# Routing in two three-group rankings, a reordered first expert, and a last expert finished in slot order

### What is the reference?

```python
x = x + g1 * mix                                   # mixing: a 1024x1024 product, gated, added
h2 = rmsnorm(x, norm2) * (1.0 + sc2) + sh2
# expert_choice_ffn(h2): 16 experts; context and latent rows are routed apart
aff = softmax(h2 @ w_router)                       # (rows, 16)
top_w, top_idx = lax.top_k(swapaxes(aff, 1, 2), cap)   # cap = 2 * rows / 16: 128 latent, 16 context
xs = h2[bidx, top_idx]
hid = silu(xs @ w_g) * (xs @ w_u)                  # per expert, 1024 -> 1024
ys = (hid @ w_d) * top_w[..., None]
x = x + g2 * zeros_like(h2).at[bidx, top_idx].add(ys)
y = rmsnorm(x, final_norm)                         # context and latent rows are both returned
```

### What was edited?

HALF1 holds six tiles in three partition groups of 256 columns, HALF2 the folded result, the third group's best, tiles 6 and 7 and the context, also in 256 columns. The rounds of the first ranking all stand behind the residual of tile 7, in between its other steps and those of tile 8; TensorE's order in the last mixing tile is altered. Four products of the ties become two, and CX, and the clearing of two PSUM banks, move from the expert stage into the mixing. In expert 0 the first slot waits for half of the rows; places and numbers of expert 1 come later. At the end the eight latent tiles are read as the other 15 experts left them, normalised and stored; the last expert's 128 rows are gathered again (XG), get their own result, are normalised and written over the stored rows by an indirect DMA, which waits for all eight stores. Only the context tile keeps the one-hot product.

```diff
-        HALF2 = mx("HALF2", [P, 3 * P])
+        HALF2 = mx("HALF2", [P, 2 * P])
@@ mixing: sync, tensor
+                sp.dma_start(CX[:], consts[:, C_END:C_END + P + 1]).then_inc(cx_in, 16)
                 mix_half(TL, 0)
                 router(TL - 2)
+                mix_ready(TL, 1)
+                mix_part(TL, 1, 0, 6)
+                rows_t(TL - 1)
+                mix_part(TL, 1, 6, 12)
                 affinity_t(TL - 2)
-                mix_ready(TL, 1)
-                mix_part(TL, 1, 0, 12)
-                rows_t(TL - 1)
+                router(TL - 1)
                 mix_part(TL, 1, 12, 18)
-                router(TL - 1)
+                affinity_t(TL - 1)
                 mix_part(TL, 1, 18, 3 * KT)
-                affinity_t(TL - 1)
...
-                above, equal = COUNT[:, 0, P - 1:P], COUNT[:, 1, P - 1:P]
-                nc.tensor.matmul(PS[3][:, 8:9], GRP[:, 0, :], above, start=True, stop=False)
-                nc.tensor.matmul(PS[3][:, 8:9], GRP[:, 1, :], equal, start=False, stop=True)
-                nc.tensor.matmul(PS[3][:, 9:10], GRP[:, 1, :], above, start=True, stop=True)
-                nc.tensor.matmul(PS[3][:, 10:11], GRP[:, 1, :], equal, start=True, stop=True)
-                nc.tensor.matmul(PS[3][:, 11:12], GRP[:, 0, :], above, start=True, stop=True).then_inc(tallied, 1)
+                totals = COUNT[:, :, P - 1:P].rearrange("p a o -> p (a o)")
+                for i in range(2):
+                    ins = nc.tensor.matmul(PS[3][:, 8 + 2 * i:10 + 2 * i], GRP[:, i, :], totals, start=True, stop=True)
+                ins.then_inc(tallied, 1)
@@ mixing: vector
-                rounds1 = lambda a, b: rounds(a, b, HALF1[0:32 + NE, :], TOP1[0:32 + NE])
+                rounds1 = lambda a, b: rounds(a, b, HALF1[0:64 + NE, :], TOP1[0:64 + NE])
+                nc.vector.memset(PS[6][:], 0.0)
+                nc.vector.memset(PS[7][:], 0.0).then_inc(banks_set, 1)
...
-                    if i == 6:
-                        dve.wait_ge(aft_made, 4)
-                        rounds1(0, 4)
-                    if i == 7:
-                        rounds1(8, 12)
+                    if i == TL - 1:
+                        affinity_rows(5)
+                        dve.wait_ge(aft_made, 6)
+                        rounds1(0, 3)
                     scaled(i)
-                    if i:
+                    if 0 < i < TL - 1:
                         softmax_max(i - 1)
                         softmax_end(i - 1)
-                    if i >= 2:
+                    if i >= 2 and i < TL - 1:
                         affinity_rows(i - 2)
-                    if i == 6:
-                        rounds1(4, 8)
-                    if i == 7:
-                        rounds1(12, 16)
-                        best_of_both(TOP1, HALF2[0:NE, 0:P])
+                rounds1(3, 5)
+                softmax_max(TL - 2)
+                rounds1(5, 6)
+                softmax_end(TL - 2)
                 residual(TL, 0)
+                rounds1(6, 10)
                 affinity_rows(TL - 2)
                 softmax_max(TL - 1)
+                rounds1(10, 11)
                 softmax_end(TL - 1)
+                rounds1(11, 13)
                 affinity_rows(TL - 1)
+                rounds1(13, 16)
+                best_of_both(TOP1, HALF2[32:32 + NE, 0:P])
+                chained(nc.vector.tensor_copy(HALF2[32:32 + NE, P:2 * P], TOP1[64:64 + NE]))
                 dve.wait_ge(aft_made, TL)
-                rounds2(0, 2)
                 residual(TL, 1)
-                rounds2(2, 6)
+                rounds2(0, 4)
                 scaled(TL)
-                rounds2(6, 14)
+                rounds2(4, 12)
...
@@ experts: sync
-                for t in range(1, TN, 2):
+                for t in range(TL):
                     sp.wait_ge(f_out, t + 1)
-                    sp.dma_start(y_rows[t], residual_tile(t)).then_inc(y_stored[1], 16)
-                sp.wait_ge(y_stored[1], 64)
+                    sp.dma_start(y_rows[t], residual_tile(t)).then_inc(y_stored[t % 2], 16)
+                sp.wait_ge(f_out, len(NORM_ORDER))
+                sp.dma_start(y_rows[CTX], residual_tile(CTX)).then_inc(y_ctx, 16)
+                sp.wait_ge(y_ctx, 16)
@@ experts: gpsimd
+                pool.wait_ge(y_out, 32 * LAST)
+                pool.wait_ge(x_t, 3 * NE)
+                pool.indirect_dma_start(XG[:], None, x1_d, bass.IndirectOffsetOnAxis(IDX[:, 0, LAST:LAST + 1], 0)) \
+                    .then_inc(xs_in, 16)
+                pool.wait_ge(y_stored[0], 64)
+                pool.wait_ge(y_stored[1], 64)
+                pool.wait_ge(f_out, TL + 1)
+                pool.indirect_dma_start(y_sample[0], bass.IndirectOffsetOnAxis(IDX[:, 0, LAST:LAST + 1], 0), XG[:],
+                                        None).then_inc(y_slots, 16)
+                pool.wait_ge(y_slots, 16)
@@ experts: tensor
-                            pe.wait_ge(xh_made, 2 * e + 2)
-                            pe.wait_ge(xl_made, 3 * e + 3)
-                            pe.wait_ge(idx_made, 2 * min(e + 1, LAST) + 2)
+                            pe.wait_ge(xh_made, 2 * e + 2 if e else 1)
+                            if e:
+                                pe.wait_ge(xl_made, 3 * e + 3)
+                                pe.wait_ge(idx_made, 2 * min(e + 1, LAST) + 2)
...
-                pe.wait_ge(xl_made, 3)
-                places(1)
                 for q in range(NQ):
+                    if q == 1:
+                        pe.wait_ge(xl_made, 3)
+                        places(1)
...
-                for t in range(TL):
-                    for h in range(2):
...
-                        nc.tensor.matmul(PS[2 * (t % 2) + h][:], OHT[:, t, :], YS[:, 512 * h:512 * h + 512],
-                                         start=True, stop=True).then_inc(last_mm, 1)
+                pe.wait_ge(ys_made, 3 * LAST + 3)
                 for j in range(4):
...
@@ experts: vector (ScalarE squares and forms the norm in NORM_ORDER)
+        NORM_ORDER = list(range(TL)) + [SLOTS, CTX]
+                for i in range(TL):
+                    scale(i)
+                dve.wait_ge(used, at("d", LAST, 3) + 1)
+                dve.wait_ge(y_out, 32 * LAST)
+                dve.wait_ge(xs_in, 16)
...
+                    nc.vector.tensor_tensor(XG[:, cols], XG[:, cols], YS[:, cols], ALU.add).then_inc(slot_add, 1)
...
+                scale(TL)
+                dve.wait_ge(xf_in[CTX], 16)
+                dve.wait_ge(last_mm, 1)
+                for j in range(4):
+                    cols = slice(GW * j, GW * j + GW)
+                    ins = nc.vector.tensor_tensor(XFC[:, cols], PS[j][:, 0:GW], XFC[:, cols], ALU.add)
+                ins.then_inc(ctx_add, 1)
+                scale(TL + 1)
```

More of the change, by code:

```diff
@@ L1588, in trunk @@
         POST = mx("POST", [P, TN, NE + 1])
+        CX = mx("CX", [P, P + 1])
         after_tables = mx.at
@@ L1622, in trunk @@
         THR = sl("THR", [NE, 1])
-        TIE = sl("TIE", [P, 4])
+        TIE = sl("TIE", [P, 5])
         SELC = sl("SELC", [NE, P])
@@ L1661, in trunk @@
         grp_in = sem("grp_in")
+        cx_in = sem("cx_in")
+        banks_set = sem("banks_set")
         lists_set = sem("lists_set")
@@ L1693, in _ @@
                 sp.wait_ge(spare_in, 32)
+                sp.wait_ge(cx_in, 16)
             @block.gpsimd
@@ L1777, in router @@
                     else:
+                        pe.wait_ge(banks_set, 1)
                         pe.wait_ge(wr_in, 16)
@@ L1944, in chained @@
                     dve.wait_ge(topk, n[0])
-                LIST_OF = [HALF1[32 * (i // 2):32 * (i // 2) + NE, i % 2 * P:i % 2 * P + P] for i in range(4)]
-                LIST_OF += [HALF2[0:NE, P:2 * P]] + [HALF2[32:32 + NE, i * P:(i + 1) * P] for i in range(3)]
-                LIST_OF += [HALF2[64:64 + NE, 0:P]]
+                LIST_OF = [HALF1[32 * (i // 2):32 * (i // 2) + NE, i % 2 * P:i % 2 * P + P] for i in range(6)]
+                LIST_OF += [HALF2[0:NE, 0:P], HALF2[0:NE, P:2 * P], HALF2[64:64 + NE, 0:P]]
                 def rounds(first, last, lists, top):
@@ L1974, in _ @@
                         mix_low(i + 2)
-                    if i == 6:
-                        dve.wait_ge(aft_made, 4)
-                        rounds1(0, 4)
-                    if i == 7:
-                        rounds1(8, 12)
+                    if i == TL - 1:
+                        affinity_rows(5)
+                        dve.wait_ge(aft_made, 6)
+                        rounds1(0, 3)
                     scaled(i)
-                    if i:
+                    if 0 < i < TL - 1:
                         softmax_max(i - 1)
                         softmax_end(i - 1)
-                    if i >= 2:
+                    if i >= 2 and i < TL - 1:
                         affinity_rows(i - 2)
-                    if i == 6:
-                        rounds1(4, 8)
-                    if i == 7:
-                        rounds1(12, 16)
```

(139 more changed lines are left out.)

### Where does the old version spend its time?

One profiled execution on the slowest core, in us unless ns is written; L12 is line 12 of the kernel. 1 busy time (PEld: TensorE's weight loads), 2 busy tenths in 40 slices (PEclk: granted clock), 3 DMA queues, 4 the chain that ended last, 5 costly groups with the idle time before them and its releaser, 6 DMA issues. The chain is left out here.

```text
span 2456.0 us, 45543 instructions
## 1 busy us (share of the span) xinstructions
PE 2320.6 (94%) x17782; PEld 2052.2 (84%) x17782; DVE 1425.1 (58%) x2780; ACT 1137.3 (46%) x1847; POOL 464.4 (19%) x602
## 2 busy tenths in 40 slices
PE   5899999999999999999969998938999999999996
PEld 4899999999999999999969997836777777777773
DVE  4564545536355563645532434577787787787685
ACT  5635445444444544445420203215655655665663
POOL 0110111112111110202101103321232221223221
PEclk8999999999999999999989999968999999999998
DMA  7112121121212112021274634434888888888875
GB/s 263 37 48 66 32 81 44 54 59 42 74 37 73 43 58 64 29 84 37 66 271 158 222 114 150 174 122 164 295 304 308 296 300 312 296 296 296 301 287 187
DMA packets 230361, 377.29 MB, mean 154 GB/s; under 512 B 12215, under 2 KB 162055, under 8 KB 230190
## 3 DMA queue, kind: packets, MB, share of 16 engines
q1 hardware_dynamic: 214948, 328.14, 37.3%
q0 software_dynamic: 15072, 46.54, 6.8%
q10 hardware_dynamic: 170, 0.05, 0.0%
HBM read 330.75 MB, written 44.07 MB: 153 GB/s over the span
## 5 line engine op out<-in xcount | busy, mean ns | idle before, releaser
L731 PE MATMUL bank<-HT,W 128*128 128x384 f32 x5760 | 1048.6, 338 | 11.9 <-ACT HT L310 7.6
L731 PEld LDWEIGHTS bank<-HT,W 128*128 128x128 f32 x5760 | 995.5, 188 | 15.9 <-issue 8.1
L2403 DVE TENSOR_TENSOR WL<-WF,WH 128x2048 fp32r<-128x2048 f32 x192 | 433.4, 2284 | 157.0 <-ACT WH L2308 156.9
L2308 ACT ACTIVATE WH<-WF 128x2048 fp32r<-128x2048 f32 x192 | 358.5, 1917 | 207.2 <-DMA WF<-in_w_e_down_dram 126.6
L1465 PE MATMUL bank<-YO,W 128*128 128x384 f32 x960 | 177.2, 341 | 16.4 <-ACT YO L1483 16.4
L1465 PEld LDWEIGHTS bank<-YO,W 128*128 128x128 f32 x960 | 169.7, 192 | 18.5 <-issue 16.7
L2172 POOL DMA_INDIRECT x_d<-YS,IDX x15 | 84.1, 5608 | 505.2 <-DVE YS L2441 505.2
L2248 PE MATMUL bank<-WH,XH 128*128 128x512 f32 x512 | 167.5, 409 | 1.1 <-DVE IDX L2396 1.1
L2248 PE MATMUL bank<-WH,XL 128*128 128x512 f32 x512 | 159.2, 392 | 0.0
L2254 PE MATMUL bank<-WL,XH 128*128 128x512 f32 x512 | 137.8, 391 | 0.0
L1306 POOL TENSOR_TENSOR KH<-X 128x256 f32<-128x256 f32 x32 | 26.4, 835 | 551.3 <-DVE X L1074 380.7
(11 more groups left out here) (299 smaller groups left out, 3429.2 us busy)
## 6 DMA issues: line engine op xcount, KB each, us to landing
WF<-in_w_e_gate_dram SPq DMA_DIRECT2D x64, 1024.0 KB, 8.1
WF<-in_w_e_up_dram SPq DMA_DIRECT2D x64, 1024.0 KB, 8.0
WF<-in_w_e_down_dram SPq DMA_DIRECT2D x64, 1024.0 KB, 9.8
W_FULL<-in_w_in_dram SPq DMA_DIRECT2D x80, 512.0 KB, 3.7
AM<-in_w_ada_dram SPq DMA_DIRECT2D x16, 1024.0 KB, 5.5
sg_d<-QR SPq DMA_DIRECT2D x48, 192.0 KB, 1.9
GL<-sg_d POOLq DMA_DIRECT2D x48, 192.0 KB, 3.3
AW<-in_w_ada_dram SPq DMA_DIRECT2D x4, 2048.0 KB, 17.1
```

The costliest lines, as they stand in the source:

```text
L731: ins = nc.tensor.matmul(bank[:, 0:CH], W[:, slot, a, k, :], HT[:, b, k, at * CH:(at + 1) * CH], start=(i == 0 and k == 0), stop=(i == 2 a ...
L2308: nc.scalar.activation(WH[:, q % NR_], WF[:, q % 8], ACT.Copy).then_inc(h_made, 1)
L2403: nc.vector.tensor_tensor(WL[:, q % NR_], WF[:, q % 8], WH[:, q % NR_].bitcast(F32), ALU.subtract).then_inc(l_made, 1)
```

### What were the times without the change?

| what | us |
| --- | --- |
| time before, median of 3 runs | 2462.17 (2460.3 to 2464.15) |
| the profiled execution's own time | 2457.89 |
| its span | 2456.0 |
| busy TensorE / VectorE / ScalarE / GpSimd | 2320.6 / 1425.1 / 1137.3 / 464.4 |
| second ranking, first maximum to fold | 1615.32 to 1639.14 |
| first product of expert 0 | 1664.70 |
| last product of the last expert's weights ends, about | 2421.1 |
| last scaled tile done | 2446.86 |

### What happened to the run time?

Change in run time: -1.3%.

The kernel after takes 2428.73 us (median of 4 runs, 2426.99 to 2429.75) against 2461.24 us before (the median with one further run), ratio 0.9871, 95% interval 0.9859 to 0.9882: about 32 us faster, just beyond the fast end of the range. The profiled span went from 2456.0 to 2428.1 us, 27.9 us. The other 4.6 us lie between profiled and usual executions: the one profiled before took 2457.89 us, 3.4 us under the median of that kernel's other runs, the one after 2429.75 us, 1.0 us over its own.

A forecast was written before the change was run, and what follows sets the result against it. VectorE was taken to set the pace where the routing is made, with the expert stage waiting for it. Gains of 8 + 0.6 + 1.6 + 2.8 + 10 = 23 us gave 2439 us, range 2431 to 2450.

The forecast's parts named there:

- the ending: Tail: eight row tiles normalised beside TensorE's last products, loads and stores at 372 GB/s, done near 2437 instead of 2446.9 us: 10 us.
- the ranking: Routing on VectorE: 256 instead of 384 columns, rounds spread over earlier waits; the fold comes some 8 us sooner.
- the stage entry: Start of the expert stage: the one-hot row no longer waits for CX behind two memsets, about 1.6 us.
- the first expert: Expert 0: first product follows the first XH copy and transposes, not 3.2 us later; less 0.4 us for places, 2.8 us.
- the ties: Tie arithmetic in the routing: the simpler form is worth about 0.6 us.
- The quiet end: Stretch at the kernel's end, empty of work from 2448 us on before: claimed to stay as long.
- The base: The time before the change from which the summed gain of 23 us was taken, giving 2439 us.
- the narrower rounds: Second ranking at 256 columns: a round falls from about 1.24 to 0.96 us, 16 rounds lose about 4.5 us.
- The rival: Tail transfers run serially near 165 GB/s, 60 us from 2406 us, ranking gain lost: about 2472 us; chance of slower 0.03.
- an early start: Experts between the first and the last: they start earlier and keep their rate.

### Why was the forecast too small?

The forecast said faster by 23 us, 2439 us with 2431 as the fast end; 2428.73 us was measured. Direction and mechanism were right, and the sizes were too small: the two traces differ by 27.9 us, and a further 4.6 us of the 32.5 us between the medians are in no row of them.

**The main cause.** The largest part is the ending: the eight latent tiles are normalised and stored beside the last expert's products instead of behind them. In the traces the ending, from the last expert's first down product to the end, went from 49.6 to 37.6 us, 12.0 of 27.9 us; alone on the kernel before, it brought 16.0 us (11.8 to 19.9). The gain needs the early loads: with the row loads held back until the last down products, in the kernel after, the ending took 50.0 us and nothing of the gain was left, although the 16 products and the adds of the eight tiles stay left out. How the gain is shared between the overlap and these left-out steps is not shown, since that run also started the loads 13 us later than the kernel before did. Next comes the ranking, 8.8 us sooner at its second fold, then the stage entry with the first expert, 5.7 us, and the ties, 1.4 us.

**The step that failed: the size of the ending.** The forecast gave it 10 us, and 12.0 us were measured. This is the largest miss among its terms; the first expert was 1.1 us too small, ranking and ties 0.8 us each, the entry 0.2 us. The forecast had the row loads and stores done about 26 us behind the start of the loads, and there it was right: 26.2 us (2390.24 to 2416.47). Behind them it put the slot rows and then the context tile, 5 us more. In the trace these are worked while the last stores run: the slot rows were scaled by 2414.11 us, before the last store had landed, and the context tile by 2418.41 us, 1.9 us behind it. So the context tile was done 27.9 us behind the first down product and not 30.6 us. The quiet end behind the last scaling, which the forecast left as it was, grew from 9.1 to 9.7 us.

**What the forecast did not see: the start of the loads moves.** It took the start of the row loads, 2406 us before, as given. In the trace of after they did start there, 0.3 us ahead of the first down product (0.2 us before), so the 2 us do not come from this; but the ending hangs on it. The loads wait for the indirect adds of the expert before the last. The end stands 36.0 to 38.6 us behind the start of the loads in all five traces that have the new ending. The issue of the first of these adds took 9.97 us in the trace of after. With the new ending alone on the kernel before it took 5.57 us, and the loads started 3.6 us ahead of the first down product. When VectorE was made to rest while the adds were issued, the issue took 1.57 us, the loads started 5.6 us ahead, the ending fell to 30.4 us and the kernel to 2423.27 us; there the chain of waits ran through ScalarE's norms, and the loads no longer set the end. In the kernel before this issue lay off the path; the change put it on.

**The base.** The sum was taken from the rows of an execution of 2457.89 us and set against a median of 2462.17 us, so that it stood on an execution 4.3 us faster than the usual. Even with the 27.9 us of the traces it would have given 2434 us, inside the range; what carried the result past 2431 us are mostly the 4.6 us that are in no row of the two traces. The runs of the kernel before show spans of 2456.6 us at a mean granted clock of 0.974 and 2459.5 us at 0.971, which points to TensorE's clock for part of it; which stages of the usual run carry it stays open, since no trace of a usual run before was taken.

**Ranking: right, for partly other reasons.** Forecast 8 us, measured 8.8 us. The forecast gave 4.5 us to the narrower rounds, at 0.96 us a round; its factor 0.42/0.56 on 1.24 us would have given 0.93, and 0.97 us was measured. With the second ranking 384 columns wide in the kernel after, the fold came only 3.1 us later, since 1.2 us of waits took up part of the longer rounds; the remaining 5.7 us are the new order and the waits that it fills.

**Ties and stage entry.** Ties: forecast 0.6 us, measured 1.4 us from the fold to the places, because two products replaced five (not four) on the path: the wait of VectorE for them fell from 1.77 to 0.49 us. Entry: forecast 1.6 us, measured 1.8 us.

**First expert.** Forecast 2.8 us, measured 3.2 us to the first product and 0.7 us within the gate products. The forecast counted 3.2 us from a copy that it took for the first; it was the second. From the first copy to the first product 4.07 us became 0.89 us, and the places, forecast at 0.4 us, took their time within the gate products. There TensorE's granted clock rose from 0.50 to 1.00 about 6 us behind the first product before and 4 us behind it after. That is not a sure gain: the stretch from the first weight product to the first context product took 12.7 to 14.0 us in the three traces with the old order and 11.9 to 13.3 us in the five with the new one.

**The rival.** Loads, stores and the scatter one behind another near 165 GB/s, 2472 us, with the ranking's gain lost in waits: loads and stores overlapped in part and ran at 339 to 379 GB/s, and the ranking kept waits of 1.2 us. The rate came from a stretch of before, 2400 to 2410 us, in which the row loads were issued only at 2406.21 us; from 2407 us on it was 326 GB/s. Nor did the experts take an early start back: between expert 0 and the last 727.74 us became 728.32 us.

### What carries over to other kernels?

Before work is moved under another stage, follow its first load back to what releases it: a wait that was off the path can become the one that sets the end, and then its spread is the spread of the forecast. Put a step behind a transfer only where it waits for that transfer: the slot rows and the context tile waited for their own inputs and were worked beside the last stores. Size a stage from several occurrences of the row that gates it (the same add took 3.41, 5.6 and 9.97 us within one trace), and widen the range by the distance between the profiled execution and the median. A short pause of a busy engine can pay when it lets another engine issue its transfer: 3.9 us of VectorE's rest brought 5.5 us between the medians here, although TensorE lost some 1.5 us by it.

### What did the runs show of the hardware?

GpSimd's issue of an indirect add lasts as long as VectorE subtracts weights without a gap. The add of 128 rows took 1.57 us with VectorE at rest, and 5.57 and 9.97 us beside two and four subtractions in a row (4.49 and 8.88 us); in these two it ended 1.44 us behind the last of them (2395.13 against 2393.69 us, 2384.76 against 2383.32 us). A pause of 0.52 us was enough to let it through.

The Trainium skill's page "SBUF — State Buffer", section "Who interferes with whom", says that a VectorE instruction with two SBUF inputs contends with a GpSimd instruction that reads SBUF; the trace agrees, by these lengths, for subtractions with two SBUF inputs and an add that reads its indices there. The same section of the Trainium skill tells of a probe in which `tensor_tensor` did not stall a DMA, and infers as the reason that it takes only the read interface of the shared ports while making a DMA's descriptors needs the write interface; here the measurement decides against that for an indirect add, 9.97 us beside four such subtractions and 1.57 us without. Whether it is the reading of the indices that waits, no run here shows.

What makes VectorE fall behind by four subtractions in one execution and two in another was not tried; in the trace with two, the third waited 0.52 us for ScalarE's copy of the weights.

TensorE's clock behind idle time also differed between executions: after the wait in front of the last down products, the way to their context products took 11.1 us in the trace of before and 12.5 us in that of after, with a granted clock of 1.00 over 2400 to 2410 us in the former and 0.83 over 2390 to 2400 us in the latter. In the trace of after that lay off the path, which runs from the loads.
